# Mixer loop of a decoder trunk: residual add, sink sums and first convolution products issued on Pool, row maxima negated, loop places changed

**Profiler page.** How to read it: one execution, slowest core, us unless ns; L and a number is a source line. 1 busy time by engine, 2 the same in 40 slices (tenths; PEclk the granted TensorE clock), 3 DMA queues, 4 the chain that set the end, 5 groups by cost and what they waited for, 6 DMA issues and landing times.

```text
span 5708.0 us, 82977 instructions; the slowest of 8 cores (5685.1 to 5708.0 us)
## 1 busy us (share of the span) xinstructions
PE 5140.9 (90%) x29656; PEld 2451.6 (43%) x29656; DVE 2073.0 (36%) x3422; ACT 1902.3 (33%) x4389; POOL 475.5 (8%) x734
## 2 busy tenths in 40 slices
PE   7978999699987999789996899967999869998799
PEld 3434444344443444344443444433444334444344
DVE  2263223612254222622236322355232462323722
ACT  2353313513244223523234322335232351323521
POOL 1011010110000010110100001010100001010010
PEclk9989999899998999899998999988999879999799
DMA  8316371163513552164621435232543316252061
GB/s 151 50 34 100 51 122 34 34 115 59 83 39 63 82 98 46 30 109 108 110 51 26 82 63 99 36 62 52 94 68 63 66 27 109 44 98 55 12 104 47
DMA packets 133603, 396.10 MB, mean 69 GB/s; under 512 B 14416, under 2 KB 18128, under 8 KB 133072
## 3 DMA queue, kind: packets, MB, share of 16 engines
q0 software_dynamic: 115872, 333.58, 36.1%
q1 hardware_dynamic: 17328, 57.19, 3.5%
HBM read 714.43 MB, written 17.97 MB: 128 GB/s over the span
## 4 chain that ended last, share of the span: by engine, by line
PE 78%; DVE 9%; ACT 6%; issue 3%; DMA 3%; POOL 0%; DVEq 0%; ACTq 0%; SPq 0%; POOLq 0%
PE p L433 76%; ACT sb_junk L441 2%; PE p L438 2%; ACT sb_t L441 2%; DVE sb_WD L447 1%; ACT sb_WD L441 1%; DVE sb_t L447 1%; DMA o_kn<-sb_WD 1%; DVE sb_WD L444 1%; DVE sb_BIG L444 1%; DVE sb_X L492 1%; DMA sb_X<-xin 1%; DVE sb_t L911 1%; DMA o_kv<-sb_WD 1%; DVE sb_t L444 1%
## 5 line engine op out<-in xcount | busy, mean ns | idle before, releaser
L433 PE MATMUL p<-sb_H,sb_t 128*128 128x512 bf16 (+1 forms) x15840 | 2897.2, 346 | 70.2 <-ACT sb_BIG L441 45.9
L433 PEld LDWEIGHTS p<-sb_H,sb_t 128*128 128x128 bf16 x15840 | 1344.6, 99 | 1598.1 <-issue 144.6
L433 PE MATMUL p<-sb_WD,sb_BIG 128*128 128x512 bf16 (+2 forms) x6052 | 1315.2, 377 | 4.0 <-DVE sb_WD L454 4.0
L444 DVE TENSOR_TENSOR sb_BIG<-p,sb_t 128x512 bf16<-128x512 f32 (+3 forms) x920 | 535.3, 596 | 2047.0 <-PE p L433 1977.9
L441 ACT ACTIVATE sb_t<-p 128x512 f32<-128x512 f32 (+1 forms) x920 | 479.9, 523 | 2039.5 <-PE p L433 2021.9
L433 PEld LDWEIGHTS p<-sb_WD,sb_BIG 128*128 128x128 bf16 (+1 forms) x6052 | 586.5, 99 | 686.0 <-issue 9.6
L447 DVE SCALAR_TENSOR_TENSOR sb_tmp<-p,sb_t,sb_gP 128x1024 f32<-128x1024 f32 (+1 forms) x204 | 261.3, 1281 | 725.3 <-ACT sb_t L441 725.3
L441 ACT ACTIVATE sb_junk<-p 128x1024 bf16<-128x1024 f32 (+1 forms) x204 | 209.2, 1026 | 641.3 <-PE p L433 641.0
L433 PE MATMUL p<-sb_t,sb_WD 128*128 128x512 bf16 (+1 forms) x1088 | 348.8, 490 | 78.2 <-ACT sb_WD L441 66.0
L107 POOL DMA_DIRECT2D sb_t<-w_gu x352 | 191.1, 544 | 2449.2 <-PE p L433 2389.9
L447 DVE SCALAR_TENSOR_TENSOR sb_t<-sb_X,sb_t,sb_gN 128x1024 bf16<-128x1024 f32 (+1 forms) x204 | 261.5, 1282 | 329.6 <-ACT sb_t L441 326.6
(11 more groups left out here) (90 smaller groups left out, 2187.6 us busy)
## 6 DMA issues: line engine op xcount, KB each, us to landing
sb_t<-w_gu POOLq DMA_DIRECT2D x352, 512.0 KB, 6.4
sb_WD<-w_dn POOLq DMA_DIRECT2D x176, 512.0 KB, 8.4
sb_t<-w_in POOLq DMA_DIRECT2D x64, 512.0 KB, 6.1
sb_t<-w_out POOLq DMA_DIRECT2D x32, 512.0 KB, 6.3
sb_gN<-gn SPq DMA_DIRECT2D x24, 512.0 KB, 5.4
sb_gP<-gn SPq DMA_DIRECT2D x24, 512.0 KB, 7.0
sb_X<-xin SPq DMA_DIRECT2D x16, 512.0 KB, 8.3
yo<-sb_X SPq DMA_DIRECT2D x16, 512.0 KB, 2.6
```

What stands on the lines that cost most here:

```text
L433: k.I("pe", lambda e: e.matmul(out, lhsT=lhsT, rhs=rhs, start=start, stop=stop), reads=reads, writes=writes)
L444: k.I("dve", lambda e: e.tensor_tensor(out=out, in0=in0, in1=in1, op=op), reads=reads, writes=writes)
```

**Old kernel.**

| what | value |
|---|---|
| time, median of 3 runs | 5709.36 us (5707.01 to 5876.59) |
| profiled execution: its own time, and its span | 5709.56 us, 5708.0 us |
| spans of the eight cores in it | 5685.1 to 5708.0 us |
| PE (matmul) busy | 5140.9 us, 90% |
| DVE (VectorE) busy | 2073.0 us, 36% |
| ACT (ScalarE) busy | 1902.3 us, 33% |
| POOL (GpSimd) busy | 475.5 us, 8% |
| chain that ended last, by engine | PE 78%, DVE 9%, ACT 6%, issue 3%, DMA 3%, POOL 0% |

**Task.**

```python
def sink_softmax(scores, sink):
    m = jnp.maximum(jnp.max(scores, axis=-1, keepdims=True), sink)
    p = jnp.exp(scores - m)
    return p / (jnp.sum(p, axis=-1, keepdims=True) + jnp.exp(sink - m))

def short_conv(zp, w_conv, T):
    y = zp[:, 0:T] * w_conv[0]
    for j in range(1, CONV_W):          # CONV_W = 3
        y = y + zp[:, j:j + T] * w_conv[j]
    return y

# per layer
xp = half_ffn(xp, g[0], g[1], w_ffn_gu[l, 0], w_ffn_down[l, 0])
mp, kp, vp, cp = mixer_prompt(rms_norm(xp, g[2]), ...)   # gMLP, window attention, short conv
xp = xp + rms_norm(mp, g[3])                             # the residual add
xp = half_ffn(xp, g[4], g[5], w_ffn_gu[l, 1], w_ffn_down[l, 1])
```

**Patch.** Five things are changed in the mixer. (1) Stage C, the residual add of a 128x1024 f32 block, is issued on Pool instead of DVE. (2) In stage M the row maximum comes out of the reduction negated; it is combined with the negated sinks by a minimum, so that the multiplication by -1 falls away. The negated sinks are made once at the start by one DVE instruction. (3) The sum of the sink and the negated maximum (ES) is issued on Pool. (4) The first of the three convolution products of a prompt chunk (CV) is issued on Pool; four such products fall in each mixer part. (5) PERIOD and the places of 19 stages are new. Some stages change their order within a period: S moves ahead by 2.16, W0 comes behind P0 and E1, Y, B and C later, T1 and T2 earlier.

```diff
--- before.py
+++ after.py
@@ -214,18 +214,18 @@
         self.items = list(self.all)
 
 
-PERIOD = 12.86
-OFF = {"S": 1.58, "M0": 1.6, "M1": 1.62, "E0": 3.86, "G": 4.73, "W0": 5.9, "E1": 7.1, "P0": 8.11, "Q0": 8.89, "P1": 8.91,
-       "Q1": 8.93, "V0": 9.06, "V1": 9.08, "W1": 9.19, "W2": 9.21, "N": 9.23, "Y": 11.54, "T1": 16.12, "U": 16.22, "O": 17.82,
-       "A": 20.18, "B": 22.75, "C": 26.35, "D": 29.29, "F": 32.33, "T2": 36.29, "H": 38.26}
-ON = {"Q0": "dve", "Q1": "dve", "W0": "dve", "U": "act", "H": "act", "C": "dve", "LN": "pool"}
+PERIOD = 12.70
+OFF = {"S": -0.58, "M0": 1.6, "M1": 1.62, "E0": 3.86, "G": 4.73, "P0": 5.9, "E1": 7.21, "W0": 7.86, "Q0": 8.89, "P1": 8.91,
+       "V0": 8.91, "Q1": 8.93, "V1": 9.08, "W1": 9.19, "W2": 9.21, "N": 9.23, "Y": 13.36, "T1": 14.68, "U": 16.41, "O": 18.02,
+       "A": 20.38, "B": 24.07, "C": 26.54, "D": 29.49, "F": 32.53, "T2": 34.73, "H": 38.46}
+ON = {"Q0": "dve", "Q1": "dve", "W0": "dve", "U": "act", "H": "act", "C": "pool", "LN": "pool", "ES": "pool", "CV": "pool"}
 FILL0, FZ, FC, FLN, FLNP = -0.95, 3.47, 3.90, 9.34, 16.69
 C_ID, C_TRIL, C_MS, C_E4 = 0, 128, 256, 320
 C_TOT = 576
 BT_P, BT_S = 0, 2048
 BT_TOT = 2816
-P_WC, P_SK, P_SR = 0, 24, 56
-P_TOT = 60
+P_WC, P_SK, P_SR, P_NS = 0, 24, 56, 60
+P_IN, P_TOT = 60, 92
 
 
 def _consts():
@@ -292,7 +292,7 @@
     gsg_d = din("gsg", [4, 256])
     gn_d = din("gn", [4, 6, 1024])
     gm_d = din("gm", [4, 1024])
-    prm_d = din("prm", [128, P_TOT])
+    prm_d = din("prm", [128, P_IN])
     cf_d = din("cf", [128, C_TOT])
     cb_d = din("cb", [128, BT_TOT])
 
@@ -352,7 +352,8 @@
     epsR = Reg()
     k.dma("pool", cf.ap(), cf_d, writes=[cfR])
     k.dma("pool", btab.ap(), cb_d, writes=[btR])
-    k.dma("sp", prm.ap(), prm_d, writes=[prmR])
+    k.dma("sp", prm[:, 0:P_IN], prm_d, writes=[prmR])
+    k.I("dve", lambda e: e.tensor_single_scalar(out=prm[:, P_NS:P_NS + 32], in_=prm[:, P_SK:P_SK + 32], scalar=-1.0, op=ALU.mult), reads=[prmR], writes=[prmR])
     k.I("dve", lambda e: e.memset(epsb[:, 0:1], EPS), writes=[epsR])
     k.I("dve", lambda e: e.memset(epsb[:, 1:2], 4.0 * EPS), writes=[epsR])
     ident = cf[:, C_ID:C_ID + 128]
@@ -867,7 +868,7 @@
                 zr = [zsR, prmR]
                 av = a[:, 0:64].rearrange("p (b t) -> p b t", t=4)
                 zz = [zs[:, cc, :, j:j + 4] for j in range(3)]
-            ts(av, zz[2], wc[2], ALU.mult, zr, [aR])
+            k.I(ON["CV"] if c < 2 else "dve", lambda e: e.tensor_single_scalar(out=av, in_=zz[2], scalar=wc[2], op=ALU.mult), reads=zr, writes=[aR])
             stt(av, zz[1], wc[1], av, ALU.mult, ALU.add, zr + [aR], [aR])
             stt(av, zz[0], wc[0], av, ALU.mult, ALU.add, zr + [aR], [aR])
             fb = fbank()
@@ -881,6 +882,7 @@
             fb.free(bk_)
 
         skh = prm[:, P_SK + l * 8:P_SK + l * 8 + 8]
+        nskh = prm[:, P_NS + l * 8:P_NS + l * 8 + 8]
         sks = prm[:, P_SR + l:P_SR + l + 1]
 
         class Prompt:
@@ -909,10 +911,10 @@
                 dd, q0, sa, saR, se, seR = self.dd, self.q0, self.sa, self.saR[kv], self.se, self.seR[kv]
                 o, p = kv * 4, 8 + kv * 4
                 k.I("dve", lambda e: e.tensor_reduce(out=sa[:, o:o + 4], in_=dd[kv][0].ap().rearrange("p (h j) -> p h j", h=4)[:, :, q0:256],
-                    axis=AX.X, op=ALU.max), reads=dd[kv][1], writes=[saR])
-                tt(sa[:, o:o + 4], sa[:, o:o + 4], skh[:, o:o + 4], ALU.max, [saR, prmR], [saR])
-                ts(sa[:, p:p + 4], sa[:, o:o + 4], -1.0, ALU.mult, [saR], [saR])
-                tt(se[:, o:o + 4], skh[:, o:o + 4], sa[:, o:o + 4], ALU.subtract, [saR, prmR], [seR])
+                    axis=AX.X, op=ALU.max, negate=True), reads=dd[kv][1], writes=[saR])
+                tt(sa[:, p:p + 4], sa[:, o:o + 4], nskh[:, o:o + 4], ALU.min, [saR, prmR], [saR])
+                k.I(ON["ES"], lambda e: e.tensor_tensor(out=se[:, o:o + 4], in0=skh[:, o:o + 4], in1=sa[:, p:p + 4], op=ALU.add),
+                    reads=[saR, prmR], writes=[seR])
 
             def E(self, kv):
                 q0 = self.q0
@@ -1255,7 +1257,7 @@
     bsg = f(b_sgu)
     bs = np.concatenate([bsg, np.tile(bsg[:, :, 0:4], (1, 1, 16))], axis=-1)
     cf, cb = _consts()
-    prm = np.zeros((128, P_TOT), np.float32)
+    prm = np.zeros((128, P_IN), np.float32)
     prm[:, P_WC:P_WC + 24] = f(w_conv).reshape(4, 3, 2, 128).transpose(3, 0, 1, 2).reshape(128, 24)
     sk = f(attn_sinks)
     prm[:, P_SK:P_SK + 32] = np.broadcast_to(sk.reshape(1, 32), (128, 32))
```

**After the run.** Run time went up by 2.4%.

The changed kernel takes 5844.72 us (median), and the ratio to the kernel before is 1.0238 with a 95% interval of 1.0208 to 1.0268: slower by 2.4%, about 136 us, where 49 us less had been forecast. (Runs in which one die's clock was clearly lowered are left out of every comparison here; without them the kernel before lies at 5703 to 5711 us throughout, but for one run at 5749 us.)

A forecast was written before the change was run, and what follows sets the result against it. It took the FFN parts as bound by PE and the mixer loop by a chain across DVE, ACT and PE. A gain of 61 us from DVE's relief, less 12 us through Pool's queue, gave 49 us less: 5660 us, between 5605 and 5720.

The forecast's parts named there:

- The FFN parts are left alone: FFN parts: bound by PE and not touched by the change; no gain or loss counted.
- DVE is the busiest engine of the loop: Mixer loops: DVE busy 86.26 of 112 us, no engine full; a chain crossing DVE, ACT and PE sets the loop.
- DVE's relief: Mixer blocks: at most 150 us from less DVE work; 0.9 us a block counted as on the chain, 61 us.
- The add would take about 2.1 us on Pool: Residual add on Pool: about 2.1 us, estimated from 1.04 us for a 128x512 product there.
- Pool gives back 12 us through its queue: Pool's queue: convolution products or sink sums behind layer norms hold DVE or ACT, 0.5 us for each of 24, 12 us.
- How it could come out slower instead: Pool's queue: waits cost ACT and DVE 0.7 us a block net, giving 5755 us; slower by over 2%: chance 0.05.

**Why the prediction was wrong.**

The forecast was 5660 us, 49 us less than before; measured were 5844.72 us. The main cause of the slowdown is the residual add on Pool. Pool's add takes 2.34 us, begins as DVE is about to run the group-norm products (called Y) of the next block, and keeps the first of them from running until it has ended: that product's mean time grew from 484 to 2005 ns over the whole run, and Y is on the chain that sets a block's length. The add alone, moved to Pool in the kernel before, made 5709 us into 5839.6 us. In the changed kernel, with 5844.72 us, putting the add back on DVE gave 5735.84 us, and leaving it on Pool but holding it until Y was done gave 5743.08 to 5743.99 us.

Two steps of the prediction failed. It put the meeting of Pool's add with DVE's work at nothing, without a reason, and that meeting costs 101 to 130 us by these runs; and it counted 61 us of gain for a lighter DVE, of which no run showed any. The steps in turn:

- *The FFN parts are left alone.* Right: PE is busy 76.48 of 78 us in the same FFN stretch before and after.
- *DVE is the busiest engine of the loop, none is full, a chain across DVE, ACT and PE sets the end.* Right.
- *DVE's relief is worth 0.9 us a block, 61 us in all, since the row maxima lie on the chain twice a block and the add delays what queues behind it.* This step failed. The chain of an ordinary block before runs through Y, its transposes, their copy, the 16 output-projection matmuls, the norm behind them, the normalising of the attention values, and Y again. Neither the add nor the row maxima are in it (in a block with a layer norm both are, as the second lines below show; there the DVE queue is on the chain). The timeline before shows why the maxima are not. The exponentials that wait for them ended at 416.18 us for the first group of heads and at 417.73 for the second. PE, whose queue has the transposes behind the output projection, turned to those of the first group at 417.66, only as the projection ended, and to those of the second about half a microsecond later (16 transposes take 1.06 us). Measured: two 0.17 us instructions fewer per block brought no difference (ratio 1.0017, interval 0.9981 to 1.0052). What the add's own 1.22 us of relief is worth was not measured free of a collision or a late start; with the add on Pool the kernel was in no run faster than before.

The lines of the timeline before that show it:

```profile
413.14 4.67 PE L433 MATMUL p<-sb_t,sb_WD 128*128 128x512 bf16 x16 [0.47 <-ACT sb_WD L441]
...
414.63 1.55 ACT L441 ACTIVATE sb_WD<-p,sb_t 128x256 bf16<-128x256 f32 x4
...
416.15 1.58 ACT L441 ACTIVATE sb_WD<-p,sb_t 128x256 bf16<-128x256 f32 x4
...
417.66 1.06 PE L438 MATMUL p<-sb_cf,sb_WD 128*128 128x128 bf16 x16
```

The add and the maxima on the chain before, in a block with a layer norm (start us, us, what):

```profile
379.43 1.14 DVE sb_X L492
380.56 1.14 DVE sb_t L911
382.45 1.24 DVE sb_t L911
```

- *The add would take about 2.1 us on Pool.* Close: 2.34 us.
- *Pool gives back 12 us through its queue, as convolution products and sink sums behind layer norms hold DVE or ACT.* The kind of loss is real. Over the whole run DVE waited 21.6 us for Pool's convolution products and ACT 6.9 us for its sink sums, and there is one more that was not foreseen: PE waited 12.4 us for output weights, where the trace before shows no such wait. In the first mixer the last of these loads was issued at 347.11 us instead of 343.20, behind two convolution products of 3.11 us together in Pool's queue. How much of these waits lengthened the kernel was not measured by itself, so that one of these numbers lies near 12 is chance. But it is not what decided: with sink sums and convolution products still on Pool and the add back on DVE the kernel took 5735.84 us.
- *How it could come out slower instead.* That was put down to waits in Pool's queue and priced at 5755 us. Most of the loss that came is no wait in a queue: Pool and DVE held each other up inside running instructions. That term was missing, and it is 1.52 us a block on Y alone (2005 less 484 ns), 97 us over the 64 blocks of prompt tokens (128.3 us of busy time less 31.0). To it comes a slower PE, which before Y's transposes now idled 3.87 us instead of 2.00: over one block its granted clock, a mean of the levels 1.2 and 2.4 GHz, was 0.80 of full speed after and 0.88 before, and the same 16 matmuls of the output projection took 5.53 us instead of 4.69. Of the 3.25 us by which that block is longer, 1.9 us lie from the squares of the group norm to the end of Y, and 1.2 us from PE's transposes of Y to the end of the output projection.
- *The new places* had no term in the sum. Alone they made 5706 to 5710 us into 5729 to 5734 us, but for one run of the kernel before at 5748.88 us.

The kernel before could have warned of the collision, both ways round. Its 128x4 maximum with the sinks took 1.09 us instead of 0.16 where it began 0.19 us into a product on Pool, and ended with it. Pool's layer-norm product took 1.04 us alone, but 1.72 us where it began 0.45 us into a DVE product of two SBUF tensors that lasted 1.27 us. Its end moved by about what was left of DVE's instruction.

```profile
366.85 1.26 POOL L765 TENSOR_TENSOR sb_BIG<-sb_WD 128x512 bf16<-128x512 f32 x1
367.04 1.09 DVE L444 TENSOR_TENSOR sb_t<-sb_t,sb_prm 128x4 f32<-128x4 f32 x1
...
388.96 1.27 DVE L447 SCALAR_TENSOR_TENSOR sb_t<-sb_X,sb_t,sb_gN 128x1024 bf16<-128x1024 f32 x1
...
389.41 1.72 POOL L765 TENSOR_TENSOR sb_WD<-sb_WD,sb_BIG 128x512 f32<-128x512 f32 x1 [2.83 <-ACT sb_BIG L441]
```

What stays open is the last part: with the add held, the kernel is still 0.62% above the one before (interval 0.40 to 0.85%), some 35 us. The runs at hand split it roughly. The new places alone account for about 23 us; shorter maxima, sink sums and convolution products on Pool added to them, for about 5 us (5735.84 us, one run); the held add, for about 8 us, and there the 128x4 minima took 669 ns in the mean against 231 with the add on DVE. Why the places cost what they do was not tried, and differences of 5 and 8 us are about the size of the spread between runs. That the add costs as much when it meets Y in another place, or when Pool's operand lies elsewhere, was not tried.

**What to carry to other kernels.**

Before moving an elementwise instruction with SBUF operands from DVE to Pool, look at what DVE runs while Pool would run it: an instruction with two SBUF inputs there stood still for as long as Pool's lasted, so a move can pay only if it falls beside DVE work that reads PSUM, or beside work off the chain. (Here it paid in no run.) And relief of the busiest engine brought nothing by itself here: read from the chain of an ordinary block whether the instruction is on it, and whether the engine that takes its result would have come to it any sooner.

**What the runs showed of the hardware.**

Pool and DVE exclude each other instruction by instruction, not by sharing. The add took 2.34 us on Pool whether it met Y or the row maxima, while two Y products that began 0.27 us behind it took 2.75 us instead of 0.88: 1.87 us more, about the 2.07 us that the add still had to run. Blocked time is counted as busy time of the blocked instruction, and on the chain it appears as "issue": no wait and no releaser points to the other engine, so it shows only as a group whose mean time has grown (484 to 2005 ns; a minimum of 128x4 from 0.16 to 1.24 us). The row maxima, which read PSUM, ran beside the add in 1.22 us, as without it. So did a DVE sum of one SBUF and one PSUM input in 0.42 us, its usual time; the lines are from the kernel before with the add on Pool and held behind the row maxima, core 0:

```profile
408.31 2.35 POOL L492 TENSOR_TENSOR sb_X<-sb_X,sb_tmp 128x1024 f32<-128x1024 f32 x1 [9.09 <-DVE sb_t L451]
408.38 0.42 DVE L444 TENSOR_TENSOR sb_BIG<-sb_BIG,p 128x256 f32<-128x256 bf16 x1
```

The Trainium skill, "SBUF — State Buffer", section "Who interferes with whom", states that a DVE instruction with two SBUF inputs contends with a GpSimd instruction that reads SBUF, that the contention is an exclusive lock in which the order of issue decides who blocks, and that a DVE instruction with at most one SBUF input, outside certain modes, does not contend. The traces agree with each, by the numbers just given and by the layer-norm product on Pool that took 1.72 us instead of 1.04 when DVE had begun first.

Also unexpected: on Pool the convolution product of 128x512 f32 by a scalar per partition took 1.56 us at the median, longer than the 1.04 us of the layer norm's 128x512 product of a tensor with a second, broadcast one. On DVE the same convolution product took 580 ns in the mean.
